# State-space steps moved into a paged decode, and the last weight requests of an expert loop reordered

### What is the reference?

```python
h = rms_norm(x, g_pre_mix) * (1 + sc1) + sh1          # adaLN from c
q_a, kv_a, kpe, z, xbc, dt_raw, gate_a, gate_b = split(h @ w_in)
o_attn = attend(...) @ w_o_attn      # latent attention; each sample reads 16 cache pages of 128 rows
xbc = silu(causal_conv(xbc)); dt = softplus(dt_raw + dt_bias); a = dt * -exp(a_log)
y, state = ssd(xs, bs, cs, dt, a, state)              # prompt: 2 chunks of 128; samples: one step
o_ssd = group_rms_norm((y + d_skip * xs) * silu(z)) @ w_o_ssd
x = x + g1 * rms_norm((sigmoid(gate_a) * o_attn + sigmoid(gate_b) * o_ssd) @ w_out, g_post_mix)
h = rms_norm(x, g_pre_ffn) * (1 + sc2) + sh2
w, idx = top6_of_64(sigmoid(h @ w_router))            # by groups
routed = sum_e w_e * (silu(h @ w_gate_e) * (h @ w_up_e)) @ w_down_e    # 64 experts, inner width 256
x = x + g2 * rms_norm(routed + shared_expert(h), g_post_ffn)
```

### What was edited?

Two parts. In the decode, the state stage's first steps move ahead. The page turns use three banks instead of four, and bank 3 serves the moved steps (`for_state`, `take_for_state`). The small transposes and their copies stand within sample 6; four transposes of x stand ahead of the last weighing and four behind the picks; the chunk ends, their difference, the small exponentials and the two large ones stand at the end of the block. Page buffers 0 and 1 change places, so that the place of `ac` is free at `weighed` 7, and its request and the last two state blocks go there; `page2` and the moved tables get fixed places. GpSimd makes the padded copies ahead of its later page requests.

In the expert loop SyncE waits, before it requests the gate-up block of expert e+6, until that of e+4 has landed. The last requests are down 60 and 61 whole, gate-up 62, gate-up 63 in two halves, then down 62 and 63 by rows of the inner width (k = 0, then k = 1, rows of 4 KB), with waits for landings between. TensorE makes the down of pair 30 at the end of pair 30, its combine between the two gate-ups of pair 31, and the last down with k outermost.

```diff
             sp.wait_ge(weighed, 6)
             load_state(sp, range(0, 6))
             sp.wait_ge(ac_stored, 16)
-            sp.wait_ge(weighed, 8)
+            sp.wait_ge(weighed, 7)
             sp.dma_start(ac[:, :, :].rearrange("p h t -> p (h t)"), ac_rows.to_broadcast([P, SH * T])).then_inc(ac_in, 16)
             load_state(sp, range(6, TS))
+            sp.wait_ge(weighed, 8)
             load_units(sp, U_OS + 1)
...
-                            if n >= 4:
-                                pe.wait_ge((turn_took_a, turn_took_d)[n % 2], (n - 4) // 2 + 1)
+                            if n >= 3:
+                                pe.wait_ge((turn_took_a, turn_took_d)[(n - 3) % 2], (n - 3) // 2 + 1)
                             for i in range(2):
                                 at = page_at(b, g) + i * P
-                                mm = pe.transpose(bank[:, n % 4, i * P:(i + 1) * P], pg[:, m, at:at + P], ident)
+                                mm = pe.transpose(bank[:, n % 3, i * P:(i + 1) * P], pg[:, m, at:at + P], ident)
...
+                    if (b, m) in STATE_AT:
+                        for_state(STATE_AT.index((b, m)))
+
+            def for_state(n):
+
+                if n == 0:
+                    pe.wait_ge(vec_ready, 1)
+                    for i in range(NC):
+                        pe.transpose(bank[:, 3, i * SH:(i + 1) * SH], dt[:, i * CH:(i + 1) * CH], ident[0:SH, 0:SH])
+                    pe.transpose(bank[:, 3, 64:128], dt_pad, ident[0:64, 0:64])
+                    pe.transpose(bank[0:4 * KD, 3, P:2 * P], vec[:, :, :].rearrange("p a k -> p (a k)"), ident).then_inc(tm_done, 1)
+                elif n == 1:
+                    pe.wait_ge(tm_took, 1)
+                    for i in range(NC):
+                        mm = pe.transpose(bank[:, 3, i * SH:(i + 1) * SH], dta[acum_at, i * CH:(i + 1) * CH], ident[acum_at, acum_at])
+                    mm.then_inc(tm_done, 1)
+                else:
+                    if n == 2:
+                        pe.wait_ge(tm_took, 2)
+                    else:
+                        pe.wait_ge(x_took, 1)
+                    for k in range(4):
+                        mm = pe.transpose(bank[:, 3, k * P:(k + 1) * P], xc[:, 4 * (n - 2) + k, 0:CH], ident)
+                    mm.then_inc(x_done, 1)
...
+            for_state(2)
             weigh(TS - 1)
...
+            for_state(3)
...
@@ -1051,6 +1099,12 @@
             act.wait_ge(weighed, TS)
             act.wait_ge(part_took, TS - 1)
             act.copy(part[:, TS - 1, :], bank[:, 7, 0:KVL]).then_inc(last_took, 1)
+            act.wait_ge(dend_ready, 1)
+            act.activation(lastb[:, :, :], lastb[:, :, :], ACT.Exp)
+            act.activation(dend[:, :, :], dend[:, :, :], ACT.Exp).then_inc(dec_ready, 1)
+            act.wait_ge(lat_turned, 1)
+            for g in range(SG):
+                act.activation(cs[:, g, :, :], ac[:, g * HG:(g + 1) * HG, CH:TP], ACT.Exp).then_inc(cs_exp, 1)
...
+                dve.tensor_tensor(vec[:, 3, :], mod[:, 40:48, 0], pcol("g_post_ffn"), ALU.mult)
+                dve.wait_ge(pads_ready, 1)
...
+                ins.then_inc(vec_ready, 1)
+
+            def take_for_state(n):
+                if n == 0:
+                    dve.wait_ge(tm_done, 1)
+                    dve.tensor_copy(vec_t[:, :], bank[0:4 * KD, 3, P:2 * P]).then_inc(vec_took, 1)
+                    dve.tensor_copy(tm[:, 4:6, :], bank[:, 3, 64:128].rearrange("p (a h) -> p a h", a=2)[:, :, 0:SH])
+                    dve.tensor_copy(tm[:, 0:2, :], bank[:, 3, 0:2 * SH].rearrange("p (a h) -> p a h", a=2)).then_inc(tm_took, 1)
+                elif n == 1:
+                    dve.wait_ge(tm_done, 2)
+                    dve.tensor_copy(tm[:, 2:4, :], bank[:, 3, 0:2 * SH].rearrange("p (a h) -> p a h", a=2)).then_inc(tm_took, 1)
+                    dve.wait_ge(tm_took, 2)
+                else:
+                    hs = slice((n - 2) * HG, (n - 1) * HG)
+                    dve.wait_ge(x_done, n - 1)
+                    dve.tensor_tensor(xdt[:, 0, hs, :], bank[:, 3, :].rearrange("p (h d) -> p h d", d=SP_),
+                                      tm[:, 0, hs].unsqueeze(2).to_broadcast([P, HG, SP_]), ALU.mult).then_inc(x_took, 1)
...
+                if b == STATE_AT[0][0]:
+                    rows_for_state()
...
+                if (b, 2) in STATE_AT:
+                    take_for_state(STATE_AT.index((b, 2)))
...
+                if (b, 4) in STATE_AT:
+                    take_for_state(STATE_AT.index((b, 4)))
...
-            ins.then_inc(vec_ready, 1)
...
                             bank[:, 4, :].rearrange("p (n h) -> p n h", h=32)[:, :, 0:NH]).then_inc(lat_took, 1)
+            take_for_state(3)
+            dve.wait_ge(ac_in, 16)
+            for i in range(NC):
+                ins = dve.tensor_copy(lastb[:, i, :], ac[:, :, (i + 1) * CH - 1])
+            link(ins)
...
-            for b in range(NBUF - 1, TS):
-                load_fourth(pool, b)
...
             ins.then_inc(pads_ready, 1)
+            for b in range(NBUF, TS):
...
-        for i in range(NC):
-            for k in range(KI):
-                at = (i * KI + k) * P
-                mm = pe.transpose(bank[:, 2 + at // 512, at % 512:at % 512 + P], xc[:, k, i * CH:(i + 1) * CH], ident)
-            mm.then_inc(x_done, 1)
+        for k in range(KI):
+            mm = pe.transpose(bank[:, 4 + k // 4, k % 4 * P:(k % 4 + 1) * P], xc[:, k, CH:2 * CH], ident)
+        mm.then_inc(x_done, 1)
...
     def _(act):
-        act.wait_ge(vec_took, 1)
-        act.activation(ea_rows[:, :], bank[:, 0, 96:96 + SH], ACT.Exp).then_inc(er_ready, 1)
-        act.wait_ge(dend_ready, 1)
-        act.activation(lastb[:, :, :], lastb[:, :, :], ACT.Exp)
-        act.activation(dend[:, :, :], dend[:, :, :], ACT.Exp).then_inc(dec_ready, 1)
-        act.activation(cs[:, 0, :, :], ac[:, 0:HG, CH:TP], ACT.Exp).then_inc(cs_exp, 1)
-        act.activation(cs[:, 1, :, :], ac[:, HG:SH, CH:TP], ACT.Exp).then_inc(cs_exp, 1)
+        act.activation(ea_rows[:, :], tm[:, 5, :], ACT.Exp).then_inc(er_ready, 1)
         act.activation(ea[:, :, :], ac[:, :, TP:T], ACT.Exp).then_inc(ea_ready, 1)
...
-        dve.wait_ge(ac_in, 16)
-        for i in range(NC):
-            ins = dve.tensor_copy(lastb[:, i, :], ac[:, :, (i + 1) * CH - 1])
-        link(ins)
-        dve.tensor_tensor(dend[:, :, :], lastb[:, :, :], tm[:, 2:4, :], ALU.subtract).then_inc(dend_ready, 1)
-        for i in range(NC):
-            dve.wait_ge(x_done, i + 1)
-            dve.tensor_tensor(xdt[:, i, :, :], bank[:, 2 + 2 * i:4 + 2 * i, :].rearrange("p b (h d) -> p (b h) d", d=SP_),
-                              tm[:, i, :].unsqueeze(2).to_broadcast([P, SH, SP_]), ALU.mult).then_inc(x_took, 1)
-        dve.wait_ge(x_took, 2)
+        dve.wait_ge(x_done, 3)
+        dve.tensor_tensor(xdt[:, 1, :, :], bank[:, 4:6, :].rearrange("p b (h d) -> p (b h) d", d=SP_),
+                          tm[:, 1, :].unsqueeze(2).to_broadcast([P, SH, SP_]), ALU.mult).then_inc(x_took, 1)
+        dve.wait_ge(x_took, 3)
         dve.wait_ge(dec_ready, 1)
         weigh_state(0)
         dve.wait_ge(g_done, 1)
...
-            def load_dn_halves(sp, first):
+            def landed_gu(sp, e):
+sp.wait_ge(gu_in[e % SLOTS], 16 * gu_times(e))
+
+            def load_last_gu(sp, e):
+sp.wait_ge(gu_done, e - SLOTS + 1)
+for part, landed in ((slice(0, GU // 2), gu_in[e % SLOTS]), (slice(GU // 2, GU), last_gu_in)):
+    sp.dma_start(gu_at[e % SLOTS][:, part], io["w_e"][e][:, part]).then_inc(landed, 16)
+
+            def load_last_dn(sp, first):
 sp.wait_ge(half_done, (first - DSLOTS) // 2 * 2 + 2)
-for h, landed in ((0, first_half_in), (1, second_half_in)):
+for k in range(2):
     for e in (first, first + 1):
-        part = io["w_e"][e][:, GU:EW].rearrange("p (k c) -> p k c", k=2)[:, :, h * 512:(h + 1) * 512]
-        sp.dma_start(dn_w[e % DSLOTS][:, :, h * 512:(h + 1) * 512], part).then_inc(landed[first // 2 % 2], 16)
+        sp.dma_start(dn_w[e % DSLOTS][:, k, :], io["w_e"][e][:, GU + k * D:GU + (k + 1) * D]).then_inc(last_dn_in[k], 16)
...
         for e in range(NE):
-            if e + SLOTS < NE:
+            if e + SLOTS < NE - 2:
+                if e > 1:
+                    landed_gu(sp, e + SLOTS - 2)
                 load_gu(sp, e + SLOTS)
             if e % 2 and 3 <= e < NE - 7:
                 for n in (e + 3, e + 4):
                     if n != EXTRA:
                         load_dn(sp, n)
-            if e == NE - 6:
-                load_dn_halves(sp, NE - 4)
-            if e == NE - 5:
-                load_dn_halves(sp, NE - 2)
+            if e == NE - 7:
+                landed_gu(sp, NE - 4)
+                for n in (NE - 4, NE - 3):
+                    load_dn(sp, n)
+                landed_gu(sp, NE - 3)
+                load_gu(sp, NE - 2)
+                sp.wait_ge(dn_in[(NE - 3) % DSLOTS], 16 * dn_times(NE - 3))
+                load_last_gu(sp, NE - 1)
```

(76 more changed lines are left out.)

75 lines of the change are left out of this document (26 added, 49 removed).

### What did one profiled run look like?

One profiled execution on the slowest core, in us unless ns is written; L12 is line 12 of the kernel. 1 busy time (PEld: TensorE's weight loads), 2 busy tenths in 40 slices (PEclk: granted clock), 3 DMA queues, 4 the chain that ended last, 5 costly groups with the idle time before them and its releaser, 6 DMA issues.

```text
span 935.5 us, 18107 instructions
## 1 busy us (share of the span) xinstructions
PE 877.9 (94%) x7475; PEld 571.9 (61%) x7475; DVE 328.7 (35%) x794; ACT 198.7 (21%) x507; POOL 154.4 (17%) x185
## 2 busy tenths in 40 slices
PE   5999999998889899999899999999999999989897
PEld 3888888875666668756755555554555554545452
DVE  2315580047334598536323212212122121212214
ACT  2000110316223299024111111111011111111112
POOL 0000000032377000000212122121221221212110
PEclk9999999999999799999999999999999999999999
DMA  9966766727499847999899999999999999999994
GB/s 363 388 231 245 282 258 242 297 94 260 153 335 349 329 161 259 410 415 397 330 417 421 421 420 421 418 417 425 417 423 417 422 419 420 421 422 420 421 401 156
DMA packets 61236, 325.46 MB, mean 348 GB/s; under 512 B 16321, under 2 KB 25394, under 8 KB 40610
## 3 DMA queue, kind: packets, MB, share of 16 engines
q1 hardware_dynamic: 47218, 305.53, 81.2%
q0 software_dynamic: 12176, 18.56, 5.8%
q10 hardware_dynamic: 1760, 0.20, 0.2%
HBM read 326.65 MB, written 15.81 MB: 366 GB/s over the span
## 4 chain that ended last, share of the span: by engine, by line
PE 35%; DMA 12%; SPq 2%; DVE 1%; issue 0%; ACT 0%
PE bank L2382 17%; PE bank L2322 9%; PE bank L2333 4%; DMA slot_b<-in_w_e 4%; DMA x<-in_w_e 4%; DMA row_of<-in_w_e 4%; PE bank L2298 2%; SPq L1658 1%; PE bank L2392 1%; PE bank L2368 1%; SPq L1666 1%; DVE slot_b L2704 0%; DVE slot_b L2712 0%; PE bank L2352 0%; ACT slot_b L2533 0%
## 5 line engine op out<-in xcount | busy, mean ns | idle before, releaser
L420 PE MATMUL bank<-h,ring 128*128 128x264 f32 x608 | 138.4, 388 | 0.5 <-PE bank L420 0.3
L420 PEld LDWEIGHTS bank<-h,ring 128*128 128x128 f32 x608 | 114.6, 190 | 21.9 <-issue 2.8
L2606 DVE TENSOR_TENSOR hh<-sge,bank 64x256 f32<-64x256 f32 x64 | 27.1, 423 | 257.0 <-ACT sge L2515 249.9
L1678 POOL DMA_INDIRECT xg<-tok_rows,tab_g x32 | 32.1, 1002 | 331.3 <-PE bank L2298 321.3
L2515 ACT ACTIVATE sge<-bank 64x256 f32<-64x256 f32 x64 | 24.1, 377 | 270.7 <-PE bank L2382 270.7
L2322 PE MATMUL bank<-ring,ht 128*32 128x512 f32 x320 | 72.5, 595 | 8.4 <-DMA x<-in_w_e 4.5
L2382 PE MATMUL bank<-done_out,xt 128*64 128x256 f32 x704 | 78.4, 381 | 0.8 <-DVE ht L2614 0.8
L2382 PE MATMUL bank<-ring,xt 128*64 128x256 f32 x672 | 77.2, 382 | 0.3 <-ACT xt L2506 0.3
L2562 DVE COPY sq<-bank 128x512 f32<-128x512 f32 x64 | 44.3, 691 | 73.1 <-PE bank L2322 73.1
L2382 PEld LDWEIGHTS bank<-done_out,xt 128*64 128x64 f32 x704 | 50.5, 137 | 30.3 <-issue 7.2
L2382 PEld LDWEIGHTS bank<-ring,xt 128*64 128x64 f32 x672 | 46.8, 137 | 34.9 <-issue 14.1
(11 more groups left out here) (489 smaller groups left out, 1313.1 us busy)
## 6 DMA issues: line engine op xcount, KB each, us to landing
ring<-in_w_units SPq DMA_DIRECT2D x25, 2048.0 KB, 11.5
done_out<-in_w_e SPq DMA_DIRECT2D x22, 2048.0 KB
ring<-in_w_e SPq DMA_DIRECT2D x20, 2048.0 KB
slot_b<-in_w_e SPq DMA_DIRECT2D x11, 2048.0 KB
slot_f<-in_w_e SPq DMA_DIRECT2D x10, 2048.0 KB
ring<-in_w_e SPq DMA_DIRECT2D x19, 1024.0 KB
slot_b<-in_w_e SPq DMA_DIRECT2D x10, 1024.0 KB
done_out<-in_w_e SPq DMA_DIRECT2D x10, 1024.0 KB
```

The lines of the kernel that those rows point to most:

```text
L420: mm = pe.matmul(bank[:, t % NB, 0:T], w[:, j, k, :], h[:, k, :], start=(k == 0), stop=(k == KD - 1))
L1678: pool.indirect_dma_start(xg[q % AHEAD][:, :], None, tok_rows, bass.IndirectOffsetOnAxis(ap=tab_g[:, q:q + 1].bitcast(U32), axis=0), bound ...
L2606: dve.tensor_tensor(hh[e % 2][:, :], sg[e % 2][:, :], bank[LB:2 * LB, 4 + e % 2, 0:FE], ALU.mult).then_inc(hh_ready, 1)
```

### How long did it take before?

| | us |
|---|---|
| runs, median (lowest to highest) | 937.67 (936.11 to 937.75) |
| the profiled execution's own time | 937.63 |
| its span, first to last instruction | 935.5 |
| TensorE busy | 877.9 |
| VectorE / ScalarE / GpSimd busy | 328.7 / 198.7 / 154.4 |
| last combine to the end of the span | 9.5 |

### What was predicted before the run?

Weight transfers were taken to bound the loop, and TensorE's chain after pair 29's down weights to set the end. From 937.63 us, +1.8 for the tail and -0.1 for the state stage gave 939.3, range 934.8 to 941.8.

### Faster or slower?

About level: a run takes 0.43% more time than it did.

The changed kernel takes 941.23 us (median of 13 runs, 937.27 to 943.92), the kernel before 937.55 us beside it (13 runs, 935.68 to 938.76). The ratio is 1.0043, with a 95% interval of 1.0031 to 1.0054: 4.0 us slower (2.9 to 5.1). The forecast was 939.3, range 934.8 to 941.8. Two of the twelve executions of `state_back` (950.56 and 4199.82 us) fell in a second, slower state and are left out of its ratio. The kernels ran in three groups of rounds beside the kernel before: first `tail_only`, `state_only`, `cover` and `exp_back`; then `filler`, `no_landed`, `combo` and `state_back`; then `fill_first`, `fill_second`, `doubled` and `combo_no_landed`. The changed kernel itself was measured in the opening rounds only.

A forecast was written before the change was run, and what follows sets the result against it.

The forecast's parts named there:

- The bound: Expert loop: weight transfers bound it; TensorE's 24.3 us chain after pair 29's down weights land sets the end.
- The tail: Loop's end: the new order loses cover around the last inner transposes, +1.8 us, bounds nothing to 2.5.
- the sum of 1.78: Tail: TensorE gaps of 1.00 us before and 0.78 us after inner transposes, taken from the loop's first pair.
- Weights in time: Loop's tail: every transfer lands before its use, so the new request order gains nothing there.
- The margin of 0.6 at gate-up 62: Tail: gate-up 62's weights land at 911.5, TensorE needs them at 912.1; missing it costs up to 2.5 us.
- The decode: Decode end: added work and three turn banks cost 2.4 us against a 1.21 us hole; 1.2 late, bounds 0 and 2.4.
- The exit and the state stage: Decode exit 2.5 us late awaiting the broadcast row, state stage saves 2.6; shifts 0.1 us earlier, same clock.
- (c): Slower, about 942: decode delay at its bound, clock's return put off, small margin at gate-up 62; chance 0.14.
- the forecast's own range: Whole kernel: 937.5 with the exit at its lower bound to 941.2 with exit and clock at their upper ones.
- (a): Nearly no change, 937.9: clock stays up, row lands early, state stage gives back 1.5 of 1.8; chance 0.20.
- (b): Faster, about 934.5: landing waits let lagging DMA engines catch up, each landing 5 us sooner; chance 0.14.
- (d): Loop: DMA queue runs dry at some 50 landing waits, 3.7 us each, about 1,120; chance 0.02.

The follow-up runs named there:

- state_back: Kernel before with only the decode and state stage part, all that needs the broadcast row back in the state block: 0.9965, 3.3 us under before.
- tail_only: Kernel before with the loop's part of the change alone: 1.0039, 3.7 us slower than before.
- state_only: Kernel before with the decode's and state stage's part of the change alone: 1.0000 of before.
- cover: Changed kernel with pair 30's two combines moved from between the last gate-ups to around the last inner transposes: 1.0001, 0.1 us over before.
- exp_back: Changed kernel with the broadcast row's copies, subtraction and four exponentials back at the start of the state block: 1.0003, 0.3 us over before.
- filler: Changed kernel with ten unused identity transposes, six in the first and four in the second gap around the last inner transposes: 1.0023, 2.2 us over before.
- no_landed: Changed kernel without the loop's gate-up request waits on earlier landings, except those of the last requests: 1.0015, 1.4 us over before.
- combo: Changed kernel with pair 30's combines around the last inner transposes and the broadcast row's work back in the state block: 0.9964, 3.4 us under before.
- fill_first: Changed kernel with six unused identity transposes in the first tail gap alone: 1.0022, 2.1 us over before.
- fill_second: Changed kernel with four unused identity transposes in the second tail gap alone: 1.0026, 2.4 us over before.
- doubled: Changed kernel with the last SiLU and the last copy of transposed rows made twice: 1.0053, 5.0 us over before.
- combo_no_landed: combo without the loop's gate-up request waits on earlier landings, except the last ones: 0.9979, 2.0 us under before.

### Why the prediction held, and where it was short

**The bound.** Right: the loop's share, rate and down waits are as before, and the end follows TensorE's chain from the landing of pair 29's down weights.

**The tail.** The mechanism, lost cover, was right and its size short. Forecast +1.8, with 2.5 as the upper bound; the chain measures +2.09, of which the gaps are 1.61 (0.91 and 0.70 for 1.00 and 0.78) and 0.48 is the breaking up of pieces, which was left out. By the runs the term is 3.7, 4.0 and 3.6 us, past that bound. The step that fell short is the sum of 1.78: it priced the gaps at their latency alone. It left out the 0.48, and 1.5 to 1.9 us more whose cause stays open. A candidate is that TensorE, idle twice near its end, can lose its clock: one profile shows that at 1.7 us (5.34 for 3.64), which would make 3.8 of the 2.1. For it speak the kernels with idle work in the gaps (2.1 to 2.4) and `doubled` (5.0, in the same rounds as two of them). Against it, the fall was seen in one profile of five, `doubled` shows none, `no_landed` has both gaps open and measures 1.4, and the intervals of `tail_only` (2.2 to 5.2) and `filler` (0.9 to 3.4) overlap. What is shown is that useful work in the gaps brings the loss to 0.1.

**Weights in time.** Right. The margin of 0.6 at gate-up 62 was not missed in any profile, nor were the second halves of the last down.

**The decode.** Forecast 1.2 later. Sample 6 was weighed at 309.88 and 310.20 in the two profiles of the old decode, and in the twelve of the new at 309.40 to 312.54, mean 310.6: 0.6 later, with more spread than that. The end of the decode is not late at all. Where nothing waits for the row, VectorE's last copy stands at 319.67 to 321.40 (mean 320.4, four profiles), for 320.18 and 320.83 in the old decode: from the weighing of sample 6 to it 9.4 us pass for 10.3 and 10.6, as the clock no longer falls at 317.

**The exit and the state stage.** Forecast: TensorE at 323.6, shifts at 330.3, sum -0.1. The eight profiles with the exponentials ahead of the exit have TensorE at 322.25 to 325.38 (mean 323.2) and the shifts at 329.19 to 332.44 (mean 330.0); the runs say 0.0. The sum is right, with errors inside that cancel: the row took 9.4 to 9.9 us for the 8.8 assumed, but was requested sooner than assumed (310.6 for 311.1 in the mean); TensorE stood idle 3.2 to 3.7 us at the exit, not 2 to 3; and the clock was not the same. It stays full until the exit, falls there between 320.0 and 323.1 us and is back between 325.9 and 330.0, for 327.7 and 327.5 with the old decode. How far these errors offset each other is luck.

**The range.** It held, up to 941.8, by the room left for rival (c), not by the tail term; 941.23 stands at the end of the forecast's own range (941.2), which was reached there by a late exit and a late clock, and these did not cost it.

**The rivals.** (a) saw rightly that the clock stays up in the decode's holes; the exit's gap takes it back, as was held against it. (b) fell: from the loop's first request to the landing of pair 29's down weights every profile has 443.4 to 444.6 us, for 443.4 before, where 5 us less was needed. (c) named 942, near the time measured, but by a loss in the decode and the state stage, and `state_only` shows none; the nearness is chance. (d) fell: share 1.01. The Trainium skill (DMA: Bandwidth & Descriptors, "Rules for kernel authors") advises to issue a transfer early and to wait for it late; by that the loop would be slower here. The runs neither bear it out nor refute it: by the prediction's count some 10 us of transfers stay queued behind each wait, and the share stays at 1.01.

### What carries over to other kernels?

Before work is moved forward because its bytes are there, look at what it stood behind: at the end of a pipeline the last combines and downs can be the only cover for the last activation and copy. Split around the last transposes they gave back here the 4 us that the same order without them lost. A moved step should take with it only what its inputs allow: the transposes were worth 3.3 us, and an exponential that waits for a late transfer, put ahead of the same block's exit, took all of it. When two profiles differ by 1.3 us in a kernel whose runs spread over 3, run each half of the change by itself before explaining it, and measure what is to be compared in the same rounds.

### What did the runs show of the hardware?

The granted clock fell to half after two gaps of 0.9 and 0.7 us with 0.47 us of work between them, behind 20 us of unbroken matmuls, in one execution and not in four others with gaps as long or longer. At 396 us it fell in two profiles of fourteen, behind idle stretches of 2.15 and 2.18 us, and not in the twelve with 1.53 to 1.99. At the exit of the decode it fell in all eight profiles with a gap of 3.2 to 3.7 us and in two of the four with one of 0.8. The falls at the end and at 396 us each lengthen their execution by 1.7 to 2.2 us. The broadcast of one row to 128 partitions (2.16 MB) took 8.7 to 9.9 us from request to landing in every profile, with other transfers beside it in part: 218 to 248 GB/s, where weight blocks flow at 420.
